# Router from the residual, token transposes between steps of a conditioning unit, and one expert gathered alone: a two-layer trunk step on one core

**Profile.** One profiled execution on the slowest core, in us unless ns is written; L12 is line 12 of the kernel. 1 busy time (PEld: TensorE's weight loads), 2 busy tenths in 40 slices (PEclk: granted clock), 3 DMA queues, 4 the chain that ended last, 5 costly groups with the idle time before them and its releaser, 6 DMA issues.

```text
span 1307.9 us, 39834 instructions
## 1 busy us (share of the span) xinstructions
PE 1209.9 (93%) x18864; PEld 877.4 (67%) x18864; DVE 350.5 (27%) x641; ACT 231.4 (18%) x315; POOL 36.5 (3%) x61
## 2 busy tenths in 40 slices
PE   4999999999989899999999999997789999999675
PEld 4899999999979766655566666654445666665343
DVE  3658664555454520101011101000001010010122
ACT  2434353333333300011000001000000000000001
POOL 1200100000011000000000000000000000000100
PEclk8899999999989799999999999999999999999999
DMA  9957678654465899999999999999999999999993
GB/s 381 371 200 281 269 296 329 272 194 175 180 257 228 338 356 416 406 414 426 425 424 427 424 424 425 425 426 425 427 426 424 425 423 417 411 412 420 426 425 143
DMA packets 44148, 470.65 MB, mean 360 GB/s; under 512 B 5140, under 2 KB 7736, under 8 KB 9544
## 3 DMA queue, kind: packets, MB, share of 16 engines
q1 hardware_dynamic: 42248, 462.85, 85.9%
q0 software_dynamic: 1392, 4.82, 1.0%
q10 hardware_dynamic: 336, 0.34, 0.1%
HBM read 463.92 MB, written 4.06 MB: 358 GB/s over the span
## 4 chain that ended last, share of the span: by engine, by line
PE 79%; DMA 17%; DVE 2%; issue 1%; ACT 1%; POOL 0%; SPq 0%; DVEq 0%; POOLq 0%
PE ps L505 78%; DMA raw<-moe_stream 14%; DMA raw<-dense_stream 4%; ACT w_hi L1134 0%; POOL hT L1075 0%; PE ps L685 0%; PE ps L608 0%; DVE tok L1852 0%; PE ps L927 0%; DVE w_lo L1323 0%; DVE ada_rows L1368 0%; ACT hT L1151 0%; DVE xT L1442 0%; DVE hT L1766 0%; DVE hT L1411 0%
## 5 line engine op out<-in xcount | busy, mean ns | idle before, releaser
L505 PE MATMUL ps<-raw,hg 128*32 128x256 f32 x9408 | 518.4, 379 | 32.9 <-DMA raw<-moe_stream 32.9
L505 PEld LDWEIGHTS ps<-raw,hg 128*32 128x32 f32 x9408 | 306.0, 110 | 238.0 <-DMA raw<-moe_stream 22.6
L505 PE MATMUL ps<-rnd,w_hi 128*128 128x256 f32 x1632 | 299.2, 286 | 5.5 <-DVE rnd L1423 4.2
L505 PE MATMUL ps<-raw,arena 128*32 128x256 f32 x4704 | 262.5, 381 | 21.2 <-DMA raw<-moe_stream 21.2
L505 PEld LDWEIGHTS ps<-rnd,w_hi 128*128 128x128 f32 x1632 | 256.0, 193 | 9.5 <-issue 7.5
L505 PEld LDWEIGHTS ps<-raw,arena 128*32 128x32 f32 x4704 | 155.2, 110 | 124.7 <-issue 18.5
L505 PE MATMUL ps<-rnd,w_lo 128*128 128x256 f32 x816 | 232.1, 284 | 0.0
L1779 DVE TENSOR_TENSOR arena<-ps,arena 64x768 f32<-64x768 f32 (+1 forms) x48 | 41.3, 860 | 644.2 <-ACT arena L1246 644.1
L505 PEld LDWEIGHTS ps<-rnd,w_lo 128*128 128x128 f32 x816 | 157.5, 193 | 0.0
L1246 ACT ACTIVATE arena<-ps 64x768 f32<-64x768 f32 (+1 forms) x56 | 40.5, 722 | 631.6 <-PE ps L505 631.6
L1323 DVE TENSOR_TENSOR w_lo<-raw,w_hi 128x2048 fp32r<-128x2048 f32 x53 | 121.2, 2291 | 111.6 <-ACT w_hi L1134 111.5
(11 more groups left out here) (178 smaller groups left out, 417.7 us busy)
## 6 DMA issues: line engine op xcount, KB each, us to landing
raw<-moe_stream SPq DMA_DIRECT2D x168, 2048.0 KB, 22.4
raw<-dense_stream SPq DMA_DIRECT2D x101, 1024.0 KB, 8.3
y_rows<-arena SPq DMA_DIRECT2D x20, 96.0 KB, 13.7
out<-tok SPq DMA_DIRECT2D x2, 512.0 KB, 3.3
arena<-dft_constants POOLq DMA_DIRECT2D x1, 577.0 KB, 9.2
tok<-in_x_prompt SPq DMA_DIRECT2D x1, 512.0 KB, 4.4
tok<-in_x_sample SPq DMA_DIRECT2D x1, 512.0 KB, 5.3
arena<-bias_table POOLq DMA_DIRECT2D x1, 512.0 KB, 12.7
```

Of the source, the lines that this page charges most:

```text
L505: return pe.matmul(out, lhsT, rhs, start=first, stop=last, **kw)
```

**Starting point.**

| | before |
|---|---|
| median of three runs | 1308.91 us (1307.12 to 1312.84) |
| the profiled execution's own time | 1309.7 us |
| its span in the trace | 1307.9 us |
| granted TensorE clock, mean | 0.983 |
| TensorE busy | 1209.9 us (93%) |
| VectorE busy | 350.5 us (27%) |
| ScalarE busy | 231.4 us (18%) |
| chain that ended last | TensorE 79%, DMA 17%, VectorE 2% |
| TensorE idle for weights of experts | 32.9 us and 21.2 us, by the two groups of products that wait for them |

**Task.**

```python
def rmsnorm(x, g):
    return x * lax.rsqrt(jnp.mean(x * x, axis=-1, keepdims=True) + 1e-6) * g

def moe(h, router_w, router_b, w1, w3, w2):          # t: 256 tokens x 1024
    logits = t @ router_w + router_b                 # 8 experts
    top_v, top_i = lax.top_k(logits, 2)
    wts = jax.nn.softmax(top_v, axis=-1)
    gates = jnp.sum(jax.nn.one_hot(top_i, 8) * wts[..., None], axis=1)
    for e in range(8):                               # 1024 -> 3584 -> 1024
        out = out + gates[:, e:e + 1] * swiglu(t, w1[e], w3[e], w2[e])
...
# layer 1, for each of two groups of 128 tokens with its own conditioning vector:
sh1, sc1, g1, sh2, sc2, g2 = jnp.split(silu(c) @ ada_w + ada_b, 6)
x = x + g1 * fourier_mix(rmsnorm(x, norm1_g) * (1 + sc1) + sh1)
h = rmsnorm(x, norm2_g) * (1 + sc2) + sh2
x = x + g2 * moe(h)
```

**Change tried.** Three things are done differently between the mixer and the first expert. The router's product is taken of the residual `xT` with router weights that VectorE multiplies ahead of time by the norm's coefficient of each group; the norm's reciprocal root is applied to the eight logits of a token, and the shift enters as a sum over channels by a product with ones. The second group's scaling of `hT` goes from VectorE to GpSimd, and the transposes of `hT` stand after the router's product, with one step of conditioning unit 11 after each chunk. The tokens are kept whole in fp32 (`tok`), which is also the residual by rows, and split into `tok_hi` and `tok_lo` later. Expert 0 is gathered alone, in fp32, two products of 96 columns for each chunk, with a small one-hot matrix that needs no order of experts; experts 1 to 3 are gathered within expert 0's turn and 4 to 7 within expert 1's, in fp32r as before. The order of experts and the other one-hot matrices are made after the first gather.

```diff
 SLOTS = 96
 GROUPS = SLOTS // STRIP
 ROUNDS = -(-T // SLOTS)
-BATCH = 4
-BATCHES = EXPERTS // BATCH
+SETS = ((0, 1), (1, 4), (4, EXPERTS))
+SET_OF_NEXT = {0: 1, 1: 2}
 QUARTER = D // STRIPS
 PAIR = 2
 PAIR_SLOTS = 6
...
 
     raw = sb("raw", [P, RAW, HALF])
     xT = sb("xT", [P, KT, T])
-    hT = sb("hT", [P, KT, T])
     with nc.sbuf_tensor("tok_hi", [P, NG, D], F32R) as tok_hi:
         pass
+    hT = sb("hT", [P, KT, T])
     tok = sb("tok", [P, NG, D])
     cst = sb("cst", [P, CONST_N])
     vecA = sb("vecA", [P, P])
...
     order = sb("order", [P, EXPERTS], I32)
     sort_tmp = sb("sort_tmp", [P, 4 * EXPERTS * EXPERTS + 5 * EXPERTS])
     arena = sb("arena", [P, 8192])
-    with nc.sbuf_tensor("take", [P, BATCHES, NG, BATCH * SLOTS], F32R) as take:
+    with nc.sbuf_tensor("take", [P, NG * EXPERTS * SLOTS], F32R) as take_flat:
         pass
+    take = [take_flat[:, NG * a * SLOTS:NG * b * SLOTS].rearrange("p (g s) -> p g s", g=NG) for a, b in SETS]
     prob_pair = sb("prob_pair", [P, 2, 2 * 3 * P])
+    take_first = prob_pair[:, 0, 0:NG * SLOTS].rearrange("p (g s) -> p g s", g=NG)
     with ExitStack() as rounded:
         rnd = rounded.enter_context(nc.sbuf_tensor("rnd", [P, 4 * KT * T], F32R))
         w_lo = rounded.enter_context(nc.sbuf_tensor("w_lo", [P, STAGE, HALF], F32R))
...
                           part == 0 and k == 0, part == 1 and k == 3)
             return last
 
+        def ada_unit(l):
+
+            b = bank()
+            held = []
+
+            def step(i):
+                part, k = divmod(i, 4)
+                if k == 0:
+                    held[:] = [ada_weights(l, part, signals[0] + 1)]
+                last = ada_block(b, held[0], part, k)
+                if i == 3:
+                    last.then_inc(whole_used, 1)
+                if i == 7:
+                    done(last)
+
+            return step
+
         def ada_products(l, u, between=None):
 
-            b = bank()
-            for part in range(2):
-                w = ada_weights(l, part, signals[0] + 1)
-                for k in range(4):
-                    last = ada_block(b, w, part, k)
-                if part == 0:
-                    last.then_inc(whole_used, 1)
-                    if between:
-                        between()
-            done(last)
+            step = ada_unit(l)
+            for i in range(8):
+                if i == 4 and between:
+                    between()
+                step(i)
 
         def project(name, src, chunk_hook=None, by_chunk=None, half_hook=None):
 
...
             if chunks[-1] % 4 == 3:
                 last.then_inc(tok_full, 1)
 
-        def h_chunks(k, at_chunk=None):
+        def h_chunks(k, between=None):
 
             tokens_n[0] += 1
             for c in range(KT):
                 pe.wait_ge(h_ready, KT * k + c + 1)
                 pe.wait_ge(h_part, KT * (k - 1) + c + 1)
-                if at_chunk:
-                    at_chunk(c)
-                    continue
                 for g in range(NG if c < 4 else 1):
                     turn_tokens((c,), g)
-            if at_chunk:
-                for g in range(NG):
-                    turn_tokens(range(4), g)
-                turn_tokens(range(4, KT), 0)
+                if between:
+                    between(c)
             turn_tokens(range(4, KT), 1)
 
 
...
 
 
         at_turn["router"] = turn[0]
-        pe.wait_ge(in_small, 32)
         router_bank = bank()
-
-        def route(c):
+        pe.wait_ge(router_ready, 2)
+        for c in range(KT):
             for g in range(NG):
-                last = mm(router_bank[:, EXPERTS * g:EXPERTS * (g + 1)], hT[:, c, g * P:(g + 1) * P], router[:, c, :],
-                          c == 0 and g == 0, c == KT - 1, skip_group_check=True)
-            if c == KT - 1:
-                done(last)
-
-        h_chunks(3, route)
-        ada_products(1, 11)
+                mm(router_bank[:, EXPERTS * g:EXPERTS * (g + 1)], xT[:, c, g * P:(g + 1) * P], scaled_router[:, g, c, :],
+                   c == 0 and g == 0, c == KT - 1, skip_group_check=True)
+        done(mm(router_bank[:, 2 * EXPERTS:4 * EXPERTS], ones, small[:, 176:192], False, True, skip_group_check=True))
+        h_chunks(3, ada_unit(1))
         pe.wait_ge(chosen_ready, 1)
         b = bank()
         mm(b[:, 0:8], earlier, chosen[:, 0, :], True, True)
...
                                skip_group_check=True)
             return done_
 
-        def gather(batch, c, n):
-
+        def gather(r, n, c):
+
+            before, (a, b_) = len(SETS) * r + n, SETS[n]
+            bank_of_c = (6 if n else 0) + c % 2
             if c < 2:
-                pe.wait_ge(take_built, batch + 1)
+                pe.wait_ge(take_built, before + 1)
             else:
-                pe.wait_ge(hg_odd if c % 2 else hg_even, KT // 2 * batch + c // 2)
-            if batch == 0 and c % 4 == 0:
-                pe.wait_ge(tok_rest, 2 + c // 2)
-            if batch == 1 and c == 0:
+                pe.wait_ge(hg_odd if c % 2 else hg_even, KT // 2 * before + c // 2)
+            if before == 0:
+                if c % 4 == 0:
+                    pe.wait_ge(tok_copied, 4 + 2 + c // 2)
+                for g in range(NG):
+                    last = mm(ps[:, bank_of_c, 0:SLOTS], tok[:, g, c * P:(c + 1) * P], take_first[:, g, :],
+                              g == 0, g == NG - 1)
+                last.then_inc(hg_full, 1)
+                return
+            if before == 1:
+                pe.wait_ge(tok_rest, NG)
+            if n == 2 and c == 0:
                 pe.wait_ge(aux_copied, 8)
             for g in range(NG):
                 for part in (tok_hi, tok_lo):
-                    last = mm(ps[:, c % 2, 0:BATCH * SLOTS] if batch == 0 else ps[:, 6 + c % 2, 0:BATCH * SLOTS],
-                              part[:, g, c * P:(c + 1) * P], take[:, n, g, :], g == 0 and part is tok_hi,
-                              g == NG - 1 and part is tok_lo)
+                    last = mm(ps[:, bank_of_c, 0:(b_ - a) * SLOTS], part[:, g, c * P:(c + 1) * P], take[n][:, g, :],
+                              g == 0 and part is tok_hi, g == NG - 1 and part is tok_lo)
             last.then_inc(hg_full, 1)
 
         def turn_give(done_before):
...
             if job > STORED:
                 pe.wait_ge(x_added, NG * (job - STORED))
             for q in range(4):
-                if e % BATCH == 0:
-                    pe.wait_ge(hg_even, KT // 2 * batch + q + 1)
-                    pe.wait_ge(hg_odd, KT // 2 * batch + q + 1)
+                for n, (a, _b) in enumerate(SETS):
+                    if e == a:
+                        pe.wait_ge(hg_even, KT // 2 * (len(SETS) * r + n) + q + 1)
+                        pe.wait_ge(hg_odd, KT // 2 * (len(SETS) * r + n) + q + 1)
...
                 own = f[0:1, 2 * grp:2 * grp + 2]
                 pool.tensor_copy(own[:, :, :, POS:P], own[:, :, :, P // 2 - 1:0:-1]).then_inc(f_whole, 1)
         add_squares(3)
+        pool.wait_ge(coef_ready, 4)
+        for c in range(KT):
+            pool.wait_ge(h_scaled, KT * 3 + c + 1)
+            pool.tensor_scalar(hT[:, c, P:T], hT[:, c, P:T], coef[:, 3, c, 1:2], mods[:, 1, 24 + c, 1:2],
+                               ALU.mult, ALU.add).then_inc(h_part, 1)
         pool.wait_ge(evac_done, at_turn["router"])
         pool.dma_start(final_row, ins["final_g"].rearrange("(o d) -> o d", o=1).to_broadcast([P, D])).then_inc(in_final, 16)
         pool.wait_ge(rows_ready, 1)
...
             act.activation(y_slot[:, 0:groups].rearrange("p g n -> p (g n)"), wide(0, slice(0, P), groups),
                            ACT.Copy).then_inc(y_out, 1)
 
-        h_tokens(tok_hi)
-        act.wait_ge(gap_ready, 1)
-        act.activation(gap_exp, gap, ACT.Exp).then_inc(gap_exp_done, 1)
+        h_tokens(tok)
 
         def round_of(r):
             for c in range(0, KT, 2):
-                hg_copy(BATCHES * r, c, 0)
+                hg_copy(r, 0, c)
+            if r == 0:
+                for g in range(NG):
+                    act.activation(tok_hi[:, g, :], tok[:, g, :], ACT.Copy).then_inc(hi_ready, 1)
+                act.wait_ge(gap_ready, 1)
+                act.activation(gap_exp, gap, ACT.Exp).then_inc(gap_exp_done, 1)
             for e in range(EXPERTS):
-                expert(EXPERTS * r + e, BATCHES * r + e // BATCH, e)
+                expert(EXPERTS * r + e, e)
 
         round_of(0)
         most_here = act.value_load(most[0:1, 0:1], min_val=0, max_val=T + STRIP)
...
             row = ps[:, 7, 0:T]
             dve.wait_ge(row_full, k + 1)
             lag = 3 if k == 1 else 1
-            for c in range(KT + lag if k else KT):
+            for c in range(KT + lag if k in (1, 2) else KT):
                 if c < KT:
                     dve.tensor_tensor(hT[:, c, :], xT[:, c, :], row, ALU.mult).then_inc(h_scaled, 1)
-                if k >= 2 and 0 < c <= KT:
+                if k == 2 and 0 < c <= KT:
                     d = c - 1
```

(124 more changed lines are left out.)

**Predicted.** TensorE was taken to pace the first expert, so an earlier start moves the whole weight stream. The terms -3.1 - 3.2 + 4.7 gave -1.6 us: 1307 us expected, between 1301 and 1311.

**Effect.** New time over old: 1.0035, so close to no change.

| | before | after |
|---|---|---|
| median, 20 runs each | 1309.24 us (1307.12 to 1312.84) | 1313.92 us (1307.78 to 1316.70) |
| ratio, after to before | | 1.0035, interval 1.0026 to 1.0043 |
| the profiled execution's own time, its span | 1309.7, 1307.9 us | 1313.51, 1311.6 us |
| granted TensorE clock, mean | 0.983 | 0.978 |
| TensorE busy | 1209.9 us | 1221.7 us |

What follows compares the result with a forecast made beforehand.

Steps and rivals of the forecast that it cites:

- The router from the residual: Router's product before the rank count: its 32 products keep number and shape, so taking the residual removes almost nothing.
- Transposes and unit 11 stay in a row: Ahead of the rank count at 439.23 us: TensorE still does router products, transposes and unit 11 in a row.
- The small one-hot matrix near 441.4: Behind the rank count: order of experts and splitting leave the chain; matrix near 441.4 instead of 444.5 us, -3.1 us.
- expert 0's gather in 5.5 us: Just ahead of expert 0: 32 short products at the router's pace take about 5.5 instead of 8.8 us, -3.2 us.
- The added gather 4.7 us, not absorbed: Experts 1 to 3 gathered in expert 0's turn, TensorE without slack: products 4.3 us, with hand-offs 4.7 us added.
- the rival by which the weight stream paces expert 0: In expert 0's turn: if DMA, not TensorE, set the pace, the added gather would cost nothing; about 1302.5 us.
- The clock would fall in expert 0's first 8 us, +4 us: Short, loosely packed products lead into expert 0, whose first 8 us run at half speed: +4 us, about 1311 us.

**Why the prediction was wrong.**

**The main cause.** Two costs of about 7 us each turn a gain into a loss of 4.6 us, and taking away either one alone makes the kernel a little faster than before. The first, which the sum had put at nothing, is an order of TensorE's work that holds its clock low. With conditioning unit 11 (64 short products on strips of 32 columns) placed in steps between the transposes, the clock stays at 0.50 for 17 us, through most of unit 11, the count of ranks and the gather of expert 0. With the unit put back in a row behind the transposes, one line of the change, the clock was at 0.50 for some 3 us and the kernel took 1306.57 us, 0.9981 of the kernel before (0.9968 to 0.9993), against 1.0035 (1.0026 to 1.0043) for the whole change. The second is the gather of experts 1 to 3 in expert 0's turn, which had been priced at 4.7 us and cost 6.9: with it left out the kernel took 1307.36 us, 0.998 of before (0.9968 to 0.9993).

The 7 us of the clock are counted against the other order. The kernel before had itself 13.6 us at 0.50 in this stretch, about half of them at the start of its first gather, so against it the change had only some 3 us more of the slow clock; what it missed is the gain that its shorter chain has at the upper level. Against the forecast (1.6 us gained) the 3.9 us lost by the table's sum are a miss of 5.5 us: 3.3 us ahead of expert 0, which came 3.0 instead of 6.3 us earlier, and 2.2 us in the added gather.

The sums in us, each from the last step of the residual to the first extra rows in expert 1's turn, in the profiled executions; the last column is the ratio's figure for all runs, as one execution can lie some 3 us from its kernel's median. "Router's part alone" is the kernel before with the router's product of the residual, the second group's scaling on GpSimd and the interleaving, and without the split gather.

| kernel | residual to gather | gather to expert 0 | expert 0 and on | sum | against before | measured by the ratio |
|---|---|---|---|---|---|---|
| before | 20.50 | 8.71 | 117.62 | 146.83 | | |
| the change | 19.29 | 6.93 | 124.50 | 150.72 | +3.9 | +4.6 |
| unit 11 in a row | 14.95 | 4.13 | 124.58 | 143.66 | -3.2 | -2.5 |
| added gather left out | 20.56 | 6.99 | 117.63 | 145.18 | -1.7 | -2.6 |
| router's part alone | 23.45 | 8.07 | 117.62 | 149.14 | +2.3 | +1.8 |

**The router from the residual would save almost nothing.** Its 32 products took 3.74 instead of 5.97 us, so this was wrong by 2.2 us. They did not become fewer; before, most of them ran at the clock's lower level (0.54 and 0.50 from 430 to 434 us), after, all at the upper one (1.00 until 433).

**Transposes and unit 11 stay in a row and as they are in length, so the count starts when it did.** This is the step that failed. The change does not leave them in a row: it puts a step of unit 11 behind the transposes of each chunk. In the changed kernel a step of unit 11 of eight products takes 0.36 us at the upper clock and 0.59 at the lower, and two transposes 0.37 and 0.62, by the chain of waits of the changed kernel:

```profile
432.49 0.36 PE ps L513 x8
432.85 0.37 PE ps L628 x2
...
434.19 0.59 PE ps L513 x8
434.78 0.62 PE ps L628 x2
```

So it is mostly the clock and not the mere order that lengthens them: at the upper level four chunks of 0.73, four of 0.36 plus one transpose of 0.19, and the last four transposes would be 5.9 us, an estimate from these pieces. From the first transpose to the count's first product it was 8.7 us (440.78 less 432.08), against 5.37 with the unit in a row (436.12 less 430.75) and 5.16 us in the kernel before (439.23 less 434.07, where the transposes begin):

```profile
434.07 3.35 PE L608 MATMUL ps<-cst,hT 128*128 128x128 f32 x16
```

**The small one-hot matrix near 441.4, expert 0's gather in 5.5 us, and so expert 0 6.3 us earlier.** The mechanism was right: the order of experts and the splitting left the chain, and one-hot work on VectorE fell to 0.45 us. But the matrix stood at 443.7, the gather took 6.9 us at half clock, and expert 0 came 3.0 us earlier, counted from the residual (26.22 against 29.21 us). The 5.5 us had been taken from the router's 5.97 us for 32 products, a row that runs at both levels of the clock; the gather itself takes 6.9 us at the lower level and 4.1 us at the upper one. With the unit in a row expert 0 came 10.1 us earlier (19.08 us), 5.5 us of it ahead of the gather and 4.6 in it, where 3.1 and 3.2 had been forecast.

**The added gather 4.7 us, not absorbed.** That it is not absorbed was right, and with it fell the rival by which the weight stream paces expert 0: from expert 0's first product to the extra rows it was 124.50 us, and 117.63 with the added gather left out. But the term was mis-sized: 6.9 us. Its products were priced at 4.3 us, which is what they cost (32 of 0.13 us are 4.2); the hand-offs were put at 0.05 us a group and are 0.34. The kernel before had this to be read, in the second expert's turn, where the same groups come with 384 columns:

```profile
599.40 0.44 PE L505 MATMUL ps<-take,tok_hi 128*128 128x384 f32 x1
...
602.17 0.44 PE L505 MATMUL ps<-take,tok_hi 128*128 128x384 f32 x1
```

They come every 2.77 us (602.17 less 599.40) around 32 entries of the expert, which take 1.73 us at 2.59 for 48. So a group costs 1.04 us, of which four steps of 0.17 to 0.18 are only 0.7. The Trainium skill, TensorEngine Tiling (Array Packing), section Key Properties, says that a change of the tiling mode drains the engine. This trace fits it: the first product of a group holds 0.24 us instead of 0.13 until the next, the last one 0.22, and the expert's next 48 entries take 2.73 instead of 2.59 us.

**The clock would fall in expert 0's first 8 us, +4 us.** The direction was named as the strongest way to the slow side, but at the wrong place: expert 0 runs at 1.00 from its first products on (0.96 in the half microsecond from 450.5 us); the slow stretch lies ahead of it and cost 7.0 us against the order with the unit in a row, and the range ended 3 us too early. The Trainium skill, TensorE: Matmul & The Clock Gate, section Loop structure matters more than you think, says that the order of the loops decides whether products run at the upper clock; the two orders of the same 64 products and 16 transposes agree, with about 3 us and 17 us at 0.50. Its example of a bad order is one of long waits, and there the trace differs: the slow stretch here had TensorE busy 12.13 of 13.00 us.

What stays open: which feature of the interleaved order keeps the clock low, the changes between strips and full array, the transposes among them or the mix of products itself, no run here separates. The three interleaved kernels (the change, the change without the added gather, and the router's part alone) showed 17 to 20 us at 0.50 and the one with the unit in a row some 3 us, each in the one execution that was profiled. For the other executions only the mean clock of the whole kernel stands beside it, with medians of 0.9785 to 0.980 for the three and 0.984 for the one; the ranges overlap. That the slow clock carries the whole difference between the two orders is thus argued from the lengths of the pieces, while the difference itself, some 7 us, is measured.

**What to carry to other kernels.**

Read the granted clock stretch by stretch before a chain of short products is rearranged, and price each product at the level that its new neighbours leave it; a high busy share does not say that the clock is up. Keep products of one form together, in rows, where the engine is the pace; here the order alone was worth some 7 us by the two ratios. A piece of work that is moved off a chain into a stretch where the same engine has no slack came back in full here (6.9 us), with a hand-off for each group that it is cut into, so take the price of a group from a period that the trace already has, not from the step of a single product.

**What was not expected of the hardware.**

TensorE showed a busy share of 93% (12.13 of 13.00 us) within a stretch of 17 us at the lower clock level, where the same work in another order was back at the upper level after some 3 us. And going from strips of 32 columns to products of the full array and back went with 0.34 us in expert 0's turn, more than two of the products (0.13 us each) for which it was done.
